# Softmax weights, vector copies, one small projection and the linear-attention outputs, put in another order

## The edit

It has four parts. In both softmax attentions VectorE does `normalise` ahead of the chunk's `lo` of that slot instead of behind it. At the start TensorE turns the remaining vectors one slot earlier, and VectorE copies them out ahead of the first norm, with one `lo` ahead of the copies and one behind them; ScalarE does two `hi` ahead of the norm's root. Of the small projection's four column tiles VectorE copied all out; now ScalarE copies the odd ones. For the outputs of the linear attention TensorE does the two heads' products with `AT` (128 output rows) first and then those with the state `ST` (64 output rows), instead of one head after the other.

```diff
@@ -667,7 +667,7 @@
             pe.transpose(acc_bank(3)[:, 0:KT], norm_rows[0:KT, :], ident[0:KT, 0:KT]).then_inc(vec_turned, 1)
 
             def turn_convs(q):
-                if q != 6:
+                if q != 5:
                     return
                 pe.wait_ge(norms_in, 16 * 6)
                 pe.wait_ge(convs_in, 16 * 4)
@@ -776,11 +776,13 @@
                     if s == OUT_SLOT:
                         pe.wait_ge(at_masked, 1)
                         pe.wait_ge(state_done, 3 * GLA_HEADS)
-                    for h in range(2 * hs, 2 * hs + 2):
-                        o = tp[:, 2 * tb + hs, (h % 2) * GLA_DV:(h % 2 + 1) * GLA_DV]
-                        pe.matmul(o, AT[:, tb * GLA_HEADS + h, :],
+                    pair_h = range(2 * hs, 2 * hs + 2)
+                    for h in pair_h:
+                        pe.matmul(tp[:, 2 * tb + hs, (h % 2) * GLA_DV:(h % 2 + 1) * GLA_DV], AT[:, tb * GLA_HEADS + h, :],
                                   P1[:, tb, VG_COL + h * GLA_DV:VG_COL + (h + 1) * GLA_DV],
                                   start=(h % 2 == 0), stop=True, skip_group_check=True)
+                    for h in pair_h:
+                        o = tp[:, 2 * tb + hs, (h % 2) * GLA_DV:(h % 2 + 1) * GLA_DV]
                         for half_ in range(2):
                             c = 2 * tb + half_
                             if c == 0:
@@ -1131,8 +1133,9 @@
                 turn(AH, G_X1, [4 + n], 0)
                 hi(C_IN1, [4 + n])
                 squares(lambda n: (turned, G_X1 + 2 * n + 2), N_IN1, [n])
+            hi(C_IN1, range(8, 10))
             sqrt_of(N_IN1)
-            hi(C_IN1, range(8, 12))
+            hi(C_IN1, range(10, 12))
 
             def exps(n, h, S, B, M, R, extra=0):
 
@@ -1326,7 +1329,13 @@
             hi(C_DOWN1, [81])
             hi_and_turn(C_DOWN1, 82, AH, G_PLE, range(4), 2)
             hi(C_DOWN1, range(86, 92))
-            hi(C_PROJ, range(4, 8))
+            for n in range(D // NT):
+                if n % 2:
+                    act.wait_ge(chunk_used, C_PROJ + n + 1)
+                    for tb in range(TB):
+                        last = act.activation(PP[:, tb, n * NT:(n + 1) * NT], acc[:, 1, tb, :], ACT.Copy)
+                    last.then_inc(acc_free[1], 1)
+                hi(C_PROJ, [4 + n])
             start(C_PLE, AH, G_PLE, 2, slices_of(A_DOWN1), N_PLE)
 
             def gate(a, it, first=False):
@@ -1550,9 +1559,7 @@
             for n in range(8):
                 turn(AH, AL, G_X1, [n], 0)
                 lo(C_IN1, [n])
-            norm(N_IN1)
-
-            lo(C_IN1, range(8, 10))
+            lo(C_IN1, [8])
             dve.wait_ge(vec_turned, 2)
             dve.tensor_copy(gnw[:], acc_bank(3)[:, 6 * KT:6 * KT + GLA_DV // P]).then_inc(gnw_in, 1)
             dve.tensor_copy(vec[:, KT:6 * KT], acc_bank(3)[:, KT:6 * KT]).then_inc(vec_ready, 1)
@@ -1560,6 +1567,9 @@
             dve.wait_ge(vec_ready, 2)
 
             dve.tensor_tensor(nw[:, 3, :], nw[:, 3, :], nw[:, 5, :], ALU.mult).then_inc(vec_ready, 1)
+            lo(C_IN1, [9])
+            norm(N_IN1)
+
             lo(C_IN1, range(10, 12))
 
             def to_p1(n):
@@ -1698,11 +1708,11 @@
                         if p == 0:
                             dve.wait_ge(bias_masked, 1)
                         maxima(2 * p + late)
-                lo(C_IN1, [s + 4])
                 for late in range(2):
                     p = pair_at(BAND_SLOTS, s - SECOND - 1 - late)
                     if p is not None:
                         normalise(2 * p + late, 2 * p + late, PB, rsum, rrec)
+                lo(C_IN1, [s + 4])
                 p = pair_at(BAND_SLOTS, s - WEIGH)
                 if p is not None:
                     out_lo(ZH, ZL, p, p, p)
@@ -1793,10 +1803,11 @@
 
             residuals(C_DOWN1, FKT // 2, last_down, first=8)
             for n in range(D // NT):
-                dve.wait_ge(chunk_used, C_PROJ + n + 1)
-                for tb in range(TB):
-                    last = dve.tensor_copy(PP[:, tb, n * NT:(n + 1) * NT], acc[:, n % 2, tb, :])
-                last.then_inc(acc_free[n % 2], 1)
+                if n % 2 == 0:
+                    dve.wait_ge(chunk_used, C_PROJ + n + 1)
+                    for tb in range(TB):
+                        last = dve.tensor_copy(PP[:, tb, n * NT:(n + 1) * NT], acc[:, 0, tb, :])
+                    last.then_inc(acc_free[0], 1)
                 lo(C_PROJ, [4 + n])
             lo_and_turn(C_PLE, 4, AH, AL, G_PLE, range(4, 8), 2)
             norm(N_PLE)
@@ -1886,12 +1897,12 @@
                     p = pair_at(WINDOW_SLOTS, s - late)
                     if p is not None:
                         window_maxima(2 * p + late)
-                lo(C_IN2, [28 + s])
                 for late in range(2):
                     p = pair_at(WINDOW_SLOTS, s - SECOND - 1 - late)
                     if p is not None:
                         h = 2 * p + late
                         normalise(HEADS + h, h, PB2, rsum2, rrec2, 1)
+                lo(C_IN2, [28 + s])
                 p = pair_at(WINDOW_SLOTS, s - WEIGH)
                 if p is not None:
                     out_lo(AH, AL, p, p, PAIRS + p)
```

## The computation

```python
# first block
h = rms_norm(x, norm_mix_w); proj = h @ w_in
pr = softmax(q k^T * scale + bias)            # banded attention, 16 heads of 64
y_a = pr @ v
attn = where(causal, q_dec k_inv^T, 0)        # gated linear attention, chunks of 64, 4 heads
o = attn @ v + q_dec @ S_prev                 # o_intra + o_inter
x = x + (gelu(u_gate) * u_val) @ w_ffn_down
g = sigmoid(rms_norm(x) @ w_ple_gate)
x = x + g * (p @ w_ple_proj)                  # the small projection: 256 -> 2048
# second block
p = softmax([q k^T * scale - slope * dist, sink])[..., :-1]   # 16 heads of 64, window 128
ya = p @ v
```

## Baseline

| | before |
|---|---|
| median of 3 runs | 2634.28 us |
| the profiled execution's own time | 2633.08 us |
| its span in the profile | 2631.4 us |
| TensorE matmuls busy | 2604.3 us, 99% |
| TensorE weight loads busy | 2147.8 us, 82% |
| VectorE busy | 1505.6 us, 57% |
| ScalarE busy | 1300.5 us, 49% |
| share of TensorE in the chain that ended last | 97% |
| granted TensorE clock, mean | 0.999 |
| DMA, mean | 182 GB/s |

### Profiler output for the unedited kernel

The page is one execution under the profiler, slowest core; times in us unless marked ns, Lnnn a source line. Parts: engine busy times, 40 slices in busy tenths (PEclk is TensorE's granted clock), DMA queues, the critical chain, the costliest instruction groups (busy, mean ns, idle before and its releaser), DMA issues.

```text
span 2631.4 us, 35881 instructions
## 1 busy us (share of the span) xinstructions
PE 2604.3 (99%) x12534; PEld 2147.8 (82%) x12534; DVE 1505.6 (57%) x1844; ACT 1300.5 (49%) x1692; POOL 81.1 (3%) x90
## 2 busy tenths in 40 slices
PE   8999999999999999999999999999999999999998
PEld 6777788888888888888887777888888888888886
DVE  5556556777777754455756555456545454544454
ACT  5444445555555543345644465444554445454443
POOL 1000000110111100000000000000000000000000
PEclk9999999999999999999999999999999999999999
DMA  7645555666666565665665544655566666666554
GB/s 219 215 144 151 160 179 172 196 185 188 185 184 187 186 197 192 193 199 189 180 175 152 154 145 147 195 192 184 183 187 190 190 186 190 191 186 207 194 195 145
DMA packets 301397, 479.50 MB, mean 182 GB/s; under 512 B 15314, under 2 KB 123972, under 8 KB 301040
## 3 DMA queue, kind: packets, MB, share of 16 engines
q1 hardware_dynamic: 299680, 471.93, 58.3%
q0 software_dynamic: 1616, 6.20, 0.7%
HBM read 475.96 MB, written 2.10 MB: 182 GB/s over the span
## 4 chain that ended last, share of the span: by engine, by line
PE 97%; DVE 1%; ACT 1%; DMA 0%; issue 0%; ACTq 0%; SPq 0%; DVEq 0%
PE acc L564 24%; PE acc L566 24%; PE acc L565 24%; PE acc L851 12%; PE acc L849 6%; DVE WL L1487 1%; PE tp L592 1%; ACT WH L1072 1%; PE acc L848 1%; PE tp L661 1%; PE tp L653 1%; PE tp L643 1%; PE tp L695 0%; PE tp L1034 0%; PE tp L974 0%; PE tp L958 0%
## 5 line engine op out<-in xcount | busy, mean ns | idle before, releaser
L1487 DVE TENSOR_TENSOR WL<-WR,WH 128x1024 fp32r<-128x1024 f32 x892 | 1103.4, 1238 | 1011.1 <-ACT WH L1072 1007.0
L1072 ACT ACTIVATE WH<-WR 128x1024 fp32r<-128x1024 f32 x892 | 944.9, 1060 | 1232.6 <-PE acc L566 1043.1
L564 PE MATMUL acc<-WH,A 128*128 128x512 f32 x1328 | 525.4, 396 | 2.3 <-DVE vec L1559 1.7
L566 PE MATMUL acc<-WH,A 128*128 128x512 f32 x1328 | 518.0, 390 | 0.0
L565 PE MATMUL acc<-WL,A 128*128 128x512 f32 x1328 | 517.7, 390 | 0.0
L851 PE MATMUL acc<-A,WH 128*128 128x512 f32 x1320 | 467.7, 398 | 0.0
L849 PE MATMUL acc<-A,WL 128*128 128x256 f32 x1408 | 388.2, 281 | 0.0
L564 PEld LDWEIGHTS acc<-WH,A 128*128 128x128 f32 x1328 | 249.7, 188 | 60.8 <-issue 8.8
L851 PEld LDWEIGHTS acc<-A,WH 128*128 128x128 f32 x1320 | 248.0, 188 | 59.2
L566 PEld LDWEIGHTS acc<-WH,A 128*128 128x128 f32 x1328 | 249.5, 188 | 53.1
L565 PEld LDWEIGHTS acc<-WL,A 128*128 128x128 f32 x1328 | 249.9, 188 | 50.0 <-issue 0.2
(11 more groups left out here) (279 smaller groups left out, 1979.4 us busy)
## 6 DMA issues: line engine op xcount, KB each, us to landing
WR<-in_w_in_dram SPq DMA_DIRECT2D x200, 512.0 KB, 3.7
WR<-in_w_ffn_up_dram SPq DMA_DIRECT2D x176, 512.0 KB, 3.6
WR<-in_w_ffn_down_dram SPq DMA_DIRECT2D x176, 512.0 KB, 4.3
WR<-in_w_ffn_in_dram SPq DMA_DIRECT2D x176, 512.0 KB, 4.1
WR<-in_w_out_dram SPq DMA_DIRECT2D x64, 512.0 KB, 3.6
WR<-in_w_in_dram SPq DMA_DIRECT2D x64, 256.0 KB, 3.0
WR<-in_w_ple_gate_dram SPq DMA_DIRECT2D x32, 512.0 KB, 3.7
WR<-in_w_branch_a_dram SPq DMA_DIRECT2D x16, 512.0 KB, 3.6
```

What stands on the lines that cost most here:

```text
L564: pe.matmul(o, H[:, kt + k, cols], WH[:, s, k], start=begin, stop=False)
L566: mm = pe.matmul(o, L[:, kt + k, cols], WH[:, s, k], start=False, stop=end)
L1072: act.activation(WH[:, n % RING], WR[:, n % RING], ACT.Copy).then_inc(hi_done, 1)
L1487: dve.tensor_tensor(WL[:, n % RING], WR[:, n % RING], WH[:, n % RING].bitcast(F32), ALU.subtract).then_inc(lo_done, 1)
```

## Expected

The prediction took TensorE to bound the kernel at all four places, its matmuls busy for 99% of the span. Its sum was 2634.3 - 8.8 (softmax) - 1.2 (vectors) - 1.0 (linear attention) = 2623.3 us, range 2620.5 to 2627.5 us.

## Measured

The edit hardly moved the run time (-0.47%).

The changed kernel takes 2621.36 us (median of 4 runs, 2620.69 to 2621.63) against 2634.15 us of the kernel before (median of 4, 2633.63 to 2634.48): 12.8 us less, a ratio of 0.9953 with a 95% interval from 0.9941 to 0.9964. The profiled executions took 2621.12 us (span 2619.4) and 2633.08 us (span 2631.4), 12.0 us apart.

A forecast was written before the change was run, and what follows sets the result against it.

The forecast's parts named there:

- the part that gives most: Both softmax attentions: putting the division ahead of the split was to give most, about 8.8 us.
- The size of one wait: Softmax attentions, before 16 turned pairs of weights: 6.2 us idle plus 16 x 0.16 us, about 8.8 us saved.
- The correction for the overlap: Softmax waits: matmuls of 0.39 us follow every 0.23 us, so each wait costs some 0.16 us beyond its idle time.
- The split starts no later: Softmax, VectorE: the division falls into idle time, over by about 197.0, as the split's high half comes behind ScalarE's exponentials.
- Only the second head's division matters: Softmax attentions: TensorE waits for the second head's division before each of 16 turned pairs, 6.2 us by the matmuls.
- The copied vectors: Start: the 1.7 us wait for copied vectors shrinks; x's last transposes come about 0.5 us later; 1.2 us saved.
- The linear-attention outputs: Linear attention: each slot loses two of four changes of kind; at most 2.9 us by idle loads, 1.0 us taken.
- the guess from "no idle time": Linear attention: matmuls show no idle time at the changes of kind, so 1.0 us was taken instead of 2.9 us.
- The small projection: Small projection: TensorE waits for no copy and ScalarE takes on 2.6 us where it has some lead; 0 us.
- the forecast's way to a slower kernel: ScalarE falls behind the gate's chunks and earlier vectors hold up the first tile: about 2636 us; chance of slower 0.02.

## Afterwards

### Why the prediction was right, and where its terms were small

The forecast was 2623.3 us (2620.5 to 2627.5), 11.0 us faster; the change made it 12.8 us faster, 2621.36 us. The direction, the part that gives most and why it gives were right. Three terms of the sum were sized too small, and two of them rested on readings that didn't hold, which the items below name. All three missed the same way, so the sum came out near the fast end of the range, 0.9 us inside it.

The main cause is the place of the softmax division. In the kernel before, VectorE divided the second head's softmax weights only after the chunk's split (`lo`), and TensorE waited for them before the transposes of 16 pairs of heads; its matmuls show idle time before 15 of the 16. With this order changed alone, and nothing else of the change, the kernel took 2623.97 us against 2633.63 us; with it alone undone in the changed kernel, 2630.77 us. So 9 to 10 of the 12.8 us are this order's. Both attentions' stretches on TensorE shortened by 4.56 and 4.80 us, 9.36 us in 16 pairs.

- **The size of one wait.** The forecast took the matmuls' idle time, 6.2 us, and added 0.16 us for each of 16 waits, since a matmul's modelled length (0.39 us) overlaps the next one's start, which comes after 0.23 us: 8.8 us. Measured: 9.36 us in all. In the window attention each of the eight pairs gave 4.80 / 8 = 0.60 us. In the band attention seven gave about 0.62 us each and one, whose transposes started at 243.61 us in the kernel before, only some 0.2 us: there the division ended in time for all but 0.1 us. By the starts of the same matmuls in both traces the seven first transposes lost 0.56 to 0.58 us each, as idle time and overlap together say (0.41 + 0.16). What the term left out is that the transposes themselves also ran more slowly behind a wait: from the first to the next matmuls (L643) it took 0.80 us in the first pair before (199.97 to 200.77) and 0.75 us after (196.72 to 197.47). The correction for the overlap was right to make; without it the term would have been a third too small. The weight loads' idle time, 12.9 us, was too much, as the loads also stand still for some time when nothing holds TensorE.
- **The split starts no later.** This was said because ScalarE writes the high half only after the exponentials. It held: in the changed kernel's first pair VectorE is done with the division at 194.64 us, 1.1 us after the exponentials instead of the forecast's 0.8, and then still waits 0.72 us for ScalarE before the split at 195.36.
- **Only the second head's division matters.** The forecast put all the waits down to it. With that division alone moved the kernel took 2624.15 us, within 0.2 us of the 2623.97 us with both moved, and TensorE's wait was gone.
- **The copied vectors.** Forecast 1.2 us, out of a wait of 1.7 us less about 0.5 us that the transposes of x come later. Measured 1.44 us over the stretch (11.77 to 10.33 us), in two parts by the starts of the matmuls. From the last matmul of the first column tile to the first of the second it took 2.10 us before (36.70 to 38.80) and 0.25 us after (37.35 to 37.60), 1.85 us less: the term was the modelled idle time, 1.7 us, with the overlap of above left out. The rest of the stretch grew by 0.41 us, where the forecast had 0.5. One step of this term failed: TensorE was said to wait already for splits at the last transposes of x, but in the kernel before its only wait for a split is at 9.45 us. With the later transposes a new one of 0.47 us arose, for the split of the last chunk of the first column tile. The timeline of the changed kernel, from the last chunk of the first column tile to the start of the second:

```profile
34.73 0.47 PE L564 MATMUL acc<-WH,A 128*128 128x512 f32 x1 [0.47 <-DVE WL L1496]
...
36.81 0.15 DVE L1564 COPY gnw<-acc 128x2 f32<-128x2 f32 x1
...
37.03 0.52 DVE L1566 COPY vec<-acc 128x352 f32<-128x352 f32 x1
...
37.60 0.50 PE L564 MATMUL acc<-WH,A 128*128 128x512 f32 x1
```

The copies end at 37.55 us, just as the second column tile starts.

- **The linear-attention outputs.** A slot had four changes between matmuls with 128 columns of weights (the products with `AT` and the chunks) and matmuls with 64 (those with `ST`), and now has two. Forecast 1.0 us, a choice between nothing (the matmuls show no idle time there) and 2.9 us (the loads' idle time); that it came near is in part luck. Measured 1.46 us over the stretch: each of the four slots fell from about 2.31 to 1.96 us, whether it has two or four products with the state (the trace shows each as two matmuls). That is 0.35 us for two changes of kind, about 0.18 us each. The step that failed is the guess from "no idle time": the modelled lengths of the matmuls cover these gaps. Another reading would be that a head's second product had to wait for its first, as both add to the same result. The loads speak against it: in the kernel before they sat idle for 0.33 us at each change to 64 columns and for 0.39 us at each change back, be it to the other head's product or to the next chunk, and in the changed kernel, with the other head's product in between, still for 0.33 and 0.38 to 0.39 us. The Trainium skill, in "TensorEngine Tiling (Array Packing)", under Key Properties, states that a change of tiling mode drains TensorE while a change of tile within a mode does not. The trace agrees that a change of mode costs time, 0.18 us for each between 128 and 64 columns of weights; that it is a drain, no run here shows.
- **The small projection.** Forecast nothing, measured nothing: the stretch that holds it took 1001.33 us before and 1001.36 us after. ScalarE's two pairs of copies (1.09 us a pair) and the later high halves stayed within its lead, and TensorE's one wait there, 0.9 us for a residual sum, is the same in both. So one half of the forecast's way to a slower kernel, ScalarE falling behind the gate's chunks, didn't come true. The other half, the earlier vectors holding up the first column tile, did, but with the 0.41 us of above.

The terms measured, 9.36 + 1.44 + 1.46 + 0, make 12.3 us; the forecast's made 11.0. Fifteen further executions of the kernel before had a median of 2633.63 us, and against that the changed kernel is 12.3 us faster too. What is left up to 12.8 us is well within the interval of the ratio (9.5 to 15.5 us) and isn't assigned.

### What to carry to other kernels

Where the engine that bounds the kernel waits for a short step of another engine, and that step stands in its queue behind a longer one that is itself waiting for a third engine, put the short one first: in this kernel's first pair of heads VectorE sat idle for 0.78 us before the long split of a chunk, waiting for ScalarE, so the division of 0.75 us fitted in at no cost, and over 16 pairs the order bought some 0.6 us a time. Only the step that comes last needs to move. Size such a wait by the distance between the starts of the bounding engine's instructions, with and without it, rather than by the idle time shown between modelled ends. Also group small matmuls of a kind, for a gap can hide where the profile shows no idle matmul time.

### What the runs showed of the hardware

In the linear-attention outputs eight matmuls with the state into 64 output rows each, four for either half of the rows, take 1.02 us, and four into one half take 1.01 us. Four matmuls with `AT` into all 128 rows take 0.95 us, so eight in a row would take about twice as long as was measured. The times are the same in the changed kernel, where the halves alternate in pairs, and with both heads of one half ahead of those of the other, and in both the eight matmuls start two at a time (at 158.92, 159.18, 159.40 and 159.62 us in the second). So opposite halves are worked at the same time, and grouping them by half did not undo it, which was not expected. The Trainium skill, in "TensorEngine Tiling (Array Packing)", under Key Properties, states that different tiles can load weights and multiply in parallel; the equal times and the paired starts agree with it. How TensorE brings the two groups together in the second order is open.

The start varies by itself: the first matmul of the second column tile came at 40.08 us with the softmax order alone and at 38.25 us with only the second head's division moved, though both kernels do the same until then, and their spans differ by about as much (2623.3 and 2621.4 us). So in single traces parts of 1 to 2 us could be told apart only by stretches between landmarks, not by the spans.
